# Feed-forward ends: the last two gate and up pieces side by side, then three down products for each half of the tokens

## The diff under test

The third-last down unit (piece 8) moves behind the last gate and up units, in the order of loads as in that of products. After the last gate and up, the products of the first token half for pieces 8, 9 and 10 come first and then those of the second half. HHI and HLO get a third place. VectorE and ScalarE make the splits of the next stage's first three units in other places, the second of them in two halves on VectorE.

```diff
--- before.py
+++ after.py
@@ -68,12 +68,13 @@
 
 def u_gu(j, kh):
 
-    return kh if j == 0 else 3 * j - 1 + kh
+
+    return kh if j == 0 else 3 * j - 1 - (j == NF - 1) + kh
 
 
 def u_down(j):
 
-    return 3 * j + 4 if j < NF - 1 else 3 * NF - 1
+    return 3 * j + 4 + 2 * (j == NF - 3) if j < NF - 1 else 3 * NF - 1
 
 
 class Lane:
@@ -222,8 +223,8 @@
         c = ExitStack()
         SG = sb("SG", [128, 2, T], c=c)
         HF = sb("HF", [128, 2, T], c=c)
-        HHI = sb("HHI", [128, 2, 2, T], f32r, c=c)
-        HLO = sb("HLO", [128, 2, 2, T], f32r, c=c)
+        HHI = sb("HHI", [128, 3, 2, T], f32r, c=c)
+        HLO = sb("HLO", [128, 3, 2, T], f32r, c=c)
         c.close()
         c = ExitStack()
         GF = sb("GF", [128, HH, T], c=c)
@@ -309,7 +310,9 @@
                 for j in range(NF):
                     gate_up(l, f, j, 0)
                     gate_up(l, f, j, 1)
-                    if j:
+                    if j and j != NF - 2:
+                        if j == NF - 1:
+                            down(l, f, NF - 3)
                         down(l, f, j - 1)
                 down(l, f, NF - 1)
 
@@ -784,7 +787,7 @@
                     free(2 * a + n)
                 wh, wl = weights(u, 2)
                 for k in range(2):
-                    last = mm3(P[2 * a + n][:, :], HHI[:, j % 2, k, tok(a)], HLO[:, j % 2, k, tok(a)],
+                    last = mm3(P[2 * a + n][:, :], HHI[:, j % 3, k, tok(a)], HLO[:, j % 3, k, tok(a)],
                                wh[:, k, n * 512:n * 512 + 512], wl[:, k, n * 512:n * 512 + 512],
                                j == 0 and k == 0, j == NF - 1 and k == 1)
                 return last
@@ -802,19 +805,24 @@
                     else:
                         gate_up_columns(u0 + u_gu(j, 0), 0, j)
                     gate_up_columns(u0 + u_gu(j, 0), 1, j)
-                    d = u0 + u_down(j - 1)
-                    down(f, d, j - 1, 0, 0)
-                    down(f, d, j - 1, 0, 1)
-                    if j < NF - 1:
-                        down(f, d, j - 1, 1, 0)
-                        down(f, d, j - 1, 1, 1).then_inc(sem["unit_used"], 1)
+                    if j < NF - 2:
+                        d = u0 + u_down(j - 1)
+                        for a in range(2):
+                            for n in range(2):
+                                last = down(f, d, j - 1, a, n)
+                        last.then_inc(sem["unit_used"], 1)
+
+                for j in (NF - 3, NF - 2):
+                    for n in range(2):
+                        down(f, u0 + u_down(j), j, 0, n)
                 e = u0 + u_down(NF - 1)
                 down(f, e, NF - 1, 0, 0).then_inc(sem["acc_done"], 1)
                 holds(0, "resid")
                 down(f, e, NF - 1, 0, 1).then_inc(sem["acc_done"], 1)
                 holds(1, "resid")
-                down(f, d, NF - 2, 1, 0)
-                down(f, d, NF - 2, 1, 1).then_inc(sem["unit_used"], 1)
+                for j in (NF - 3, NF - 2):
+                    down(f, u0 + u_down(j), j, 1, 0)
+                    down(f, u0 + u_down(j), j, 1, 1).then_inc(sem["unit_used"], 1)
                 down(f, e, NF - 1, 1, 0).then_inc(sem["acc_done"], 1)
                 holds(2, "resid")
                 if i + 1 < N_LAST:
@@ -1238,30 +1246,34 @@
                         else:
                             eng.wait_ge(sem["gu_done"], act.next("gu_done"))
                         fn(SG[:, a, :], P[4 + a][:, 0:T], ACT.Silu).then_inc(act.raised("gate_done"), 1)
-                        if not a:
+                        if not a and j < NF - 1:
                             split_ffn(f, 3 * j + 3)
                     if j == NF - 1:
                         nc.scalar.preload_act_table(ACT.Sqrt)
                     for a in range(2):
                         if j:
                             eng.wait_ge(sem["h_made"], 22 * f + 2 * j + a + 1)
-                            fn(HHI[:, j % 2, a, :], HF[:, a, :], ACT.Copy).then_inc(act.raised("h_hi"), 1)
+                            fn(HHI[:, j % 3, a, :], HF[:, a, :], ACT.Copy).then_inc(act.raised("h_hi"), 1)
                         else:
                             eng.wait_ge(sem["h_turned"], act.next("h_turned"))
-                            fn(HHI[:, j % 2, :, tok(a)], two(P[6 + a][:, 0:T]), ACT.Copy).then_inc(act.raised("h_hi"), 1)
-                    split_ffn(f, 3 * j + 4)
+                            fn(HHI[:, j % 3, :, tok(a)], two(P[6 + a][:, 0:T]), ACT.Copy).then_inc(act.raised("h_hi"), 1)
+                    split_ffn(f, 3 * j + (4 if j < NF - 1 else 3))
                     if j < NF - 1:
                         split_ffn(f, 3 * j + 5)
                 square(0, 0)
                 square(0, 1)
                 rms(0)
-                split_ffn(f, 3 * NF + 2)
+                split_ffn(f, 3 * NF + 1)
                 square(1, 0)
                 if f < 3:
-                    norm_tail(RH)
-                else:
-                    square(1, 1)
-                    rms(1)
+                    xn_high(0, 0, RH)
+                    xn_high(0, 1, RH)
+                    split_ffn(f, 3 * NF + 2)
+                square(1, 1)
+                rms(1)
+                if f < 3:
+                    xn_high(1, 0, RH)
+                    xn_high(1, 1, RH)
 
             def pool_out(l):
 
@@ -1354,6 +1366,15 @@
                 eng.wait_ge(sem["hi_split"], parts_of(u))
                 V.tensor_tensor(WL[:, s, 0:width], RAW[:, s, 0:width], WH[:, s, 0:width].bitcast(f32), SUB).then_inc(sem["lo_split"], 1)
 
+            def half_lo(n):
+
+
+                s, c = slot_of(unit[0]), slice(n * 1024, n * 1024 + 1024)
+                if not n:
+                    eng.wait_ge(sem["hi_split"], parts_of(unit[0]))
+                V.tensor_tensor(WL[:, s, c], RAW[:, s, c], WH[:, s, c].bitcast(f32), SUB).then_inc(sem["lo_split"] if n else dve.raised(), 1)
+                unit[0] += n
+
             def low(dst, full, high, s):
                 V.tensor_tensor(dst, full, high.bitcast(f32), SUB).then_inc(dve.raised(s), 1)
 
@@ -1753,14 +1774,14 @@
                         if j > 1:
                             eng.wait_ge(sem["h_lo"], 22 * f + 2 * j - 1 + a)
                         V.tensor_tensor(HF[:, a, :], P[4 + a][:, T:2 * T], SG[:, a, :], MUL).then_inc(dve.raised("h_made"), 1)
-                        if not a:
+                        if not a and j < NF - 1:
                             split_lo()
                     for a in range(2):
                         eng.wait_ge(sem["h_hi"], dve.next("h_hi"))
                         if j:
-                            low(HLO[:, j % 2, a, :], HF[:, a, :], HHI[:, j % 2, a, :], "h_lo")
+                            low(HLO[:, j % 3, a, :], HF[:, a, :], HHI[:, j % 3, a, :], "h_lo")
                         else:
-                            low(HLO[:, j % 2, :, tok(a)], two(P[6 + a][:, 0:T]), HHI[:, j % 2, :, tok(a)], "h_lo")
+                            low(HLO[:, j % 3, :, tok(a)], two(P[6 + a][:, 0:T]), HHI[:, j % 3, :, tok(a)], "h_lo")
                     split_lo()
                     if j < NF - 1:
                         split_lo()
@@ -1768,10 +1789,19 @@
                     eng.wait_ge(sem["acc_done"], dve.next("acc_done"))
                     add_rows(0, n, 0.5)
                 scaled(i, 0)
+                if f < 3:
+                    half_lo(0)
                 eng.wait_ge(sem["acc_done"], dve.next("acc_done"))
                 add_rows(1, 0, 0.5)
                 if f < 3:
-                    norm_tail(i, u0 + u_down(NF - 1), 0.5)
+                    xn_low(0, 0, RH, RL)
+                    xn_low(0, 1, RH, RL)
+                    half_lo(1)
+                    eng.wait_ge(sem["unit_used"], u0 + u_down(NF - 1) + 1)
+                    add_rows(1, 1, 0.5)
+                    scaled(i, 1)
+                    xn_low(1, 0, RH, RL)
+                    xn_low(1, 1, RH, RL)
                     split_lo()
                 else:
                     eng.wait_ge(sem["unit_used"], N_UNITS)
```

## What the kernel has to compute

```python
def rmsnorm(x, g):
    xf = x.astype(jnp.float32)
    y = xf * lax.rsqrt(jnp.mean(xf * xf, axis=-1, keepdims=True) + EPS)
    return (y * g.astype(jnp.float32)).astype(x.dtype)

def swiglu(x, w_gate, w_up, w_down):          # w_gate, w_up: 1024 x 2816, w_down: 2816 x 1024
    return (jax.nn.silu(x @ w_gate) * (x @ w_up)) @ w_down
...
        x = x + 0.5 * swiglu(rmsnorm(x, ffn1_norm[l]), ffn1_w_gate[l], ffn1_w_up[l], ffn1_w_down[l])
        h = rmsnorm(x, mix_norm[l])
        x = x + hybrid_mixer(h, w_in[l], ...)
        x = x + 0.5 * swiglu(rmsnorm(x, ffn2_norm[l]), ffn2_w_gate[l], ffn2_w_up[l], ffn2_w_down[l])
    return rmsnorm(x, final_norm)
```

## Baseline

| | |
|---|---|
| time, median of three (lowest to highest) | 1418.14 us (1416.91 to 1422.86) |
| the profiled execution: time, span | 1417.53 us, 1415.7 us |
| TensorE matmuls busy | 1368.5 us (97%) |
| TensorE weight loads busy | 1261.3 us (89%) |
| VectorE busy | 879.4 us (62%) |
| ScalarE busy | 707.2 us (50%) |
| mean DMA rate | 171 GB/s |
| chain that ended last | TensorE 85%, VectorE 9%, ScalarE 3%, DMA 1% |

### Profiler output for the unedited kernel

How to read it: one execution, slowest core, us unless ns; L and a number is a source line. 1 busy time by engine, 2 the same in 40 slices (tenths; PEclk the granted TensorE clock), 3 DMA queues, 4 the chain that set the end, 5 groups by cost and what they waited for, 6 DMA issues and landing times.

```text
span 1415.7 us, 21979 instructions
## 1 busy us (share of the span) xinstructions
PE 1368.5 (97%) x9498; PEld 1261.3 (89%) x9498; DVE 879.4 (62%) x1030; ACT 707.2 (50%) x921; POOL 54.0 (4%) x68
## 2 busy tenths in 40 slices
PE   6978999979999999999999999999999999999998
PEld 5978978968999989999899997999989999899997
DVE  6996777466555556858655545645556867754553
ACT  3964766545544455345544445444455336544443
POOL 1000200000000000400000000000000400000000
PEclk9977999999999999999999999999999999999999
DMA  8201654535555565436555565566555435566552
GB/s 237 82 31 41 222 183 163 175 119 190 198 179 179 195 205 181 149 127 209 194 179 179 192 204 184 186 200 198 192 178 194 151 126 208 172 204 204 179 179 90
DMA packets 180388, 242.64 MB, mean 171 GB/s; under 512 B 7546, under 2 KB 144004, under 8 KB 180292
## 3 DMA queue, kind: packets, MB, share of 16 engines
q1 hardware_dynamic: 178548, 235.14, 50.4%
q0 software_dynamic: 1744, 6.10, 1.5%
HBM read 240.17 MB, written 1.05 MB: 170 GB/s over the span
## 4 chain that ended last, share of the span: by engine, by line
PE 85%; DVE 9%; ACT 3%; DMA 1%; issue 1%; SPq 0%; DVEq 0%; ACTq 0%
PE P L408 84%; DVE WL L1355 1%; ACT WH L944 1%; ACT TZ L1078 1%; DMA RAW<-in_w_in 1%; PE P L443 1%; DVE X L1558 0%; ACT Y L960 0%; DMA X<-in_x 0%; DVE Y L1382 0%; DMA RAW<-in_ffn_w_up 0%; DVE QQ L1603 0%; DVE TMPC L1544 0%; DVE TMPC L1541 0%; DVE TMPD L1542 0%
## 5 line engine op out<-in xcount | busy, mean ns | idle before, releaser
L1355 DVE TENSOR_TENSOR WL<-RAW,WH 128x2048 fp32r<-128x2048 f32 x214 | 487.6, 2285 | 320.9 <-ACT WH L944 320.1
L408 PE MATMUL P<-RH,WH 128*128 128x256 f32 x1856 | 516.3, 278 | 0.0
L408 PE MATMUL P<-RL,WH 128*128 128x256 f32 x1856 | 513.6, 277 | 0.0
L408 PE MATMUL P<-RH,WL 128*128 128x256 f32 x1856 | 513.6, 277 | 0.0
L944 ACT ACTIVATE WH<-RAW 128x2048 fp32r<-128x2048 f32 x214 | 406.3, 1902 | 195.6 <-DMA RAW<-in_ffn_w_down 90.3
L408 PEld LDWEIGHTS P<-RH,WH 128*128 128x128 f32 x1856 | 348.9, 188 | 1.6
L408 PEld LDWEIGHTS P<-RL,WH 128*128 128x128 f32 x1856 | 348.7, 188 | 1.6
L408 PEld LDWEIGHTS P<-RH,WL 128*128 128x128 f32 x1856 | 348.9, 188 | 0.0
L408 PE MATMUL P<-WH,HHI 128*128 128x512 f32 x352 | 137.5, 391 | 1.4 <-DVE HLO L1358 1.4
L408 PE MATMUL P<-WH,HLO 128*128 128x512 f32 x352 | 138.7, 394 | 0.0
L408 PE MATMUL P<-WL,HHI 128*128 128x512 f32 x352 | 138.0, 392 | 0.0
(11 more groups left out here) (295 smaller groups left out, 1468.5 us busy)
## 6 DMA issues: line engine op xcount, KB each, us to landing
RAW<-in_ffn_w_gate SPq DMA_DIRECT2D x88, 512.0 KB, 4.3
RAW<-in_ffn_w_up SPq DMA_DIRECT2D x88, 512.0 KB, 5.5
RAW<-in_ffn_w_down SPq DMA_DIRECT2D x44, 1024.0 KB, 5.0
RAW<-in_w_in SPq DMA_DIRECT2D x36, 1024.0 KB, 5.1
RAW<-in_attn_w_in SPq DMA_DIRECT2D x16, 1024.0 KB, 5.3
RAW<-in_ssm_w_in SPq DMA_DIRECT2D x8, 1024.0 KB, 8.1
RAW<-in_w_out SPq DMA_DIRECT2D x8, 1024.0 KB, 5.1
RAW<-in_ssm_w_glu SPq DMA_DIRECT2D x4, 1024.0 KB, 6.9
```

What stands on the lines that cost most here:

```text
L408: return nc.tensor.matmul(*a, **k)
L1355: V.tensor_tensor(WL[:, s, 0:width], RAW[:, s, 0:width], WH[:, s, 0:width].bitcast(f32), SUB).then_inc(sem["lo_split"], 1)
```

## Timing with the edit

New time over old: 0.9954, so close to no change.

| | before | after |
|---|---|---|
| time, median of five executions (lowest to highest) | 1418.14 us (1416.91 to 1422.86) | 1411.81 us (1409.89 to 1417.02) |
| ratio, 95% interval | | 0.9954 [0.9934, 0.9973] |
| the profiled execution: time, span | 1417.53, 1415.7 us | 1412.76, 1410.6 us |

The account below looks back on a forecast made before the run. TensorE was taken to bound the kernel, busy 97% of the span. Three ends saving 1.75 us each (2.1 less 0.35) and 0.5 at the fourth sum to 5.75 us: 1418.14 to 1412.4 us, between 1409.0 and 1416.0.

Parts of the forecast that it names:

- The limit: Whole kernel: TensorE bounds it, busy 97% of the span; the change can only take its waits out of four feed-forward ends.
- The waits for h and for Y: First feed-forward end: 0.5 us lost for the last low half of h and 1.6 for the scaled Y; both go.
- The wait for RL: First feed-forward end, after the transposes: 0.8 us lost behind a square, a copy and a difference; it stays.
- The size of one end: Each of the three feed-forward ends with a next stage: 2.1 us saved, 1.75 after the give-back.
- The give-back in the next stage: Half a split (2.29 / 2) before the other tokens' last add costs about 0.35 us at each of three ends.
- The last end: Fourth feed-forward's end, which has no next stage: saves 0.5 us.
- The sum: Three ends at 1.75 us each and 0.5 at the fourth: 5.75 us saved, 1418.14 to 1412.4.
- The way to a slower kernel: Adjacent gate and up pieces outrun loads, delaying SiLU and h: some 2 us net loss at four ends, 1426; slower 0.04.

## Looking back

### Why the prediction was right

The main cause: at each feed-forward's end TensorE's matmuls are the same, and the new order puts more of them in front of each wait for the h and norm chains: four down products instead of two before the last h is needed, five instead of three before the transposes of the scaled Y. Together with splits placed so that they do not hold up those chains, that shortens the three inner ends by 2.3, 3.0 and 2.4 us and the last by 0.6. With the product order kept but a whole weight split back ahead of the residual adds, 6.8 of those 7.7 us stayed; with the second and third split at their new places but the old product order only 3.9 did, and none of the 0.6. With the new product order but all splits at their old places the kernel took 1439.9 us for 1419.7 before. The last end has no next stage to split for, and there the product order does it alone: 167.5 us in all kernels with the new order, 168.1 in both with the old.

Point by point:

- The limit. Forecast: TensorE, and only its waits at the four ends can go. It does 9498 matmuls in both kernels and is busy for 97% of the span, and the ends account for the gain.
- The waits for h and for Y. Forecast: both go. At the first end TensorE sat idle for 0.34 and 1.17 us for them by the trace before and not at all after; from start to start of its matmuls that is the 0.5 and 1.6 us of the forecast. h was forecast 1.6 us ahead of its use; it was 2.0 ahead (509.73, used at 511.77).
- The wait for RL. Forecast: it stays, since the transposes, a copy and a difference follow each other. It was 0.61 and is 0.57 (0.8 and 0.7 from start to start).
- The size of one end. Forecast 2.1 us at each of three; measured 2.3, 3.0 and 2.4. The first end was sized well and taken for all. At the second, the next stage is a feed-forward too, whose unit comes as two loads; the later one was issued at 860.72, 0.8 us later into the stretch than the one load at the first end, and that unit's split held the adds (residual add 165.1 us into the stretch, against 164.4). Half of the 0.8 is the second load's turn (0.41 us after the first); the other half, 0.42, is TensorE's own: it took that much longer over the same matmuls, as it also did in one stretch of the changed kernel in another execution, so this half is no gain of the new order. After the change no load decides, and all three ends are 168.9 us long. This is the term that was mis-sized: 6.3 forecast for the three, 7.7 measured, some 7.3 without the 0.42.
- The give-back in the next stage. Forecast 0.35 us an end, since half a split stands before the last add of the other tokens; measured 0.44, 0.50 and 0.44. With the half splits taken out again it went back to nothing.
- The last end. Forecast 0.5 us, measured 0.6.
- The sum. Forecast 5.75 us, to 1412.4; the traces' ends add up to 6.9, the medians moved by 6.3 to 1411.8. The interval of the ratio is 3.8 to 9.4 us, so it is partly luck that the median came within 0.6 us of the forecast.
- The way to a slower kernel. Forecast: with the last two gate and up pieces adjacent, ScalarE meets a load that has not landed and h comes late. ScalarE does meet it in the changed kernel: at the first end the last down piece's split starts only at 503.91, after 2.83 us of idle time for its load, and the first half of SiLU behind it, 0.55 us ahead of the down products where it was 5.24 ahead before. But h is late by only 0.3 us for that (complete 3.45 us after the down products begin, for 3.11), which the four products cover. What would have cost more is the next stage's loads, and the change moves their splits out of the way: the first behind h, the third behind RH. With the splits left at their old places the same product order took 1439.9 us, 20 more than before: TensorE waited 3.9 us for h and 2.5 for RL at the first end alone. I had this danger at 1426 and put it to the last down piece's load (502.26 in the trace before), which costs no time; it is the next stage's units that make it. So the new places of the first and third split, which look like tidying, decide whether the change gains or loses.

What the traces do not split is the 20 us between the first and the third split: they were moved together, and only the two waits (3.9 for h behind the first, 2.5 for RL behind the third, of which 0.6 is there in any case) speak for each. The third place for h was not tried alone; the new order needs it.

### What to carry to other kernels

At the end of a stage, count the independent matmuls that stand between the last result and the chain that it releases, and hold back work of earlier pieces to fill it; here two more 1.4 us products at either wait, with the next stage's splits kept out of the way, were worth about 2 us an end. A reorder on TensorE moves the time at which buffers come free and so when loads land: walk through every in-order queue and ask which item now meets a load that is still under way, and put the work that others wait for ahead of it. When a wait is covered by enough work, the finer placement behind it (here a split in two halves) no longer matters and may cost.

### What the runs showed of the hardware

A wait can cost TensorE more than its length. In the kernel with the new product order and every split at its old place it sat idle for 3.89 us at the first end, and the matmuls that followed ran at half clock for a while; after the next idle stretch the same came again. Stretches of that run (columns: stretch, its length, busy time of TensorE's matmuls and weight loads, VectorE, ScalarE, GpSimd, granted clock, DMA share, GB/s; a clock of 0.50 is 1.2 GHz and 1.00 is 2.4 GHz):

```profile
515.42:517.50 2.08, 2.08 (x5) 1.69 (x6) 0.85 (x1) 1.20 (x1) 0.00 (x0) 0.53 0.00 0
...
533.70:535.70 2.00, 2.00 (x6) 1.58 (x5) 1.31 (x2) 0.00 (x0) 0.40 (x1) 0.50 0.05 13
535.70:537.70 2.00, 2.00 (x10) 1.55 (x10) 0.00 (x0) 0.00 (x0) 1.35 (x5) 0.92 0.41 170
```

The 24 matmuls from 515.42 took 7.4 us and, at 0.23 each, would take 5.5; the 18 from 531.75 took 5.96 where the changed kernel took 4.38. That is 3.5 us on top of waits of 3.9 and 2.5. The second end lost 3.9 us in this way and the third 1.9, 9.2 in all, and most of what my estimate for that run lacked (20 us for 9). It is not the same at every end, and the length of the wait does not decide it alone: behind the third end's wait for RL, 2.65 us, the 18 matmuls took 4.37 us at full clock, behind the first end's, 2.49 us, 5.96. The waits at the ends in the kernel before, 1.5 us at the longest, left the clock at 1.00.

ScalarE's switch from the SiLU table took 1.28 us (506.88 to 508.16 in the changed kernel). The Trainium skill (ScalarE: Activation LUTs, "What ACT_TABLE_LOAD costs") has about 1283 ns for the load and a drain of about 1380 ns beside it. The first agrees; the drain does not show here: in the kernel before, the load ended at 511.76 and the next activation began at 511.77, and the one ahead of the load ended 0.02 us before it.
